# Opening loads, first columns, conversions and a weight slot of a decoder layer on eight cores, reordered

## The edit

Six things are changed. On SyncE's queue the rows of tiles 1 and 2 wait for the second weight piece in place of the fourth modulation piece, and the positions, the lambda vectors and the saves of weight pieces wait for the last quarter of tile 2's rows. The first two gate and up columns of tiles 0 and 1 are computed together, chunk by chunk of the input in four banks, as each chunk of the normalised input is written; tile 2's statistics are placed earlier. In the joint pass every second conversion is dropped and later tiles take them, at every third column in place of every fourth. The mixer's buffers are laid out anew, so that the third `wm` slot lies over tile 1's activations and its first load waits for tile 1; the clearing of `qz` moves behind tile 2. The last tile is stored in four parts in place of two.

```diff
-            for k in range(NK):
-                put(x - 0.001, "hst", "N1", t, k)      # rstd, ap alike
+            a = x - (0.001 if t == LEAD[1] else 0.07)
+            for k in range(NK):
+                put(a, "hst", "N1", t, k)
...
-        if t == LEAD[-1] and f >= 3:
+        if t == LEAD[-1] and f >= 3 and f % 2:
             put(x, "conv", conv, ("up", 1, t, f))
...
-            if f == 1 and g % 4 == 1 and conv < CONVERSIONS:
+            if f == 1 and g % 3 == 1 and conv < CONVERSIONS:
...
-                if k in (3, 7):
-                    put(x + 1.02, "store", t, k // 4)
+                if k % 2:
+                    put(x + 1.02, "store", t, k // 2)
...
         kst = sb("kst", [128, 8, 512], BF16)
-        qz = sb("qz", [128, 4, 2, 2, 256], BF16)
         lat = sb("lat", [128, 5, 512], BF16)
+        WM.append(sb("wm2", [128, 2048], BF16))
         junk = sb("junk", [128, 512], BF16)
+        qm = sb("qm", [128, 4, 512], BF16)
-        WM.append(sb("wm2", [128, 2048], BF16))
         vst = sb("vst", [128, 8, 4, VW], BF16)
-        qm = sb("qm", [128, 4, 512], BF16)
+        qz = sb("qz", [128, 4, 2, 2, 256], BF16)
...
-                    at[ring + " save", i] = at[first_reader[i]] + 0.0001
+                    at[ring + " save", i] = max(at[first_reader[i]] + 0.0001, at["x", LEAD[2]] + 0.0001)
...
+        def chunked(u):
+            return u[1] == 1 and u[2] in LEAD[:2] and u[3] == 0
...
+            elif k == "gate" and chunked(u):
+                f, t, _ = u[1:]
+                four = [(half, f, t, ff) for ff in (0, 1) for half in ("gate", "up")]
+                pe.wait_ge(*wf_landed[wf_first.get(four[1], 0)])
+                for v in four:
+                    bank_free(bank[v])
+                for kk in range(NK):
+                    pe.wait_ge(S["norm_out"], N["ap", "N1", t, kk] + 1)
+                    for v in four:
+                        c = v[3]
+                        mm = pe.matmul(out=PS[bank[v]], lhsT=wv(WF[reading[v] % 6])[:, kk, c * 128:(c + 1) * 128], rhs=u_of(f, t)[:, kk, :],
+                                       start=kk == 0, stop=kk == NK - 1)
...
-                pool.wait_ge(S["down_part"], down_count(1, LEAD[1 + u[1]], 7))
+                pool.wait_ge(S["down_part"], down_count(1, LEAD[2], 7))
...
+            def opened(sp):
+                sp.wait_ge(S["h_in"][11], 16)
...
                 if t in LEAD[1:]:
-                    sp.wait_ge(S["ada_in"][3], 16)
+                    sp.wait_ge(*landed_of["wf"][1])
...
+                opened(sp)          # ahead of pos, lam and every save of a weight piece
...
-                    sp.wait_ge(*((S["up_mm"], N["up", 1, LEAD[2], 21] + 1) if i < 2 else (S["down_part"], down_count(1, LEAD[2], 7))))
+                    sp.wait_ge(*((S["up_mm"], N["up", 1, LEAD[2], 21] + 1) if i < 2 else (S["down_part"], down_count(1, LEAD[1], 7))))
```

More of the change, by code:

```diff
@@ L181, in make_plan @@
             put(x - 0.2, "x", t)
+            a = x - (0.001 if t == LEAD[1] else 0.07)
             for k in range(NK):
-                put(x - 0.001, "hst", "N1", t, k)
-            put(x - 0.001, "rstd", "N1", t)
+                put(a, "hst", "N1", t, k)
+            put(a, "rstd", "N1", t)
             for k in range(NK):
-                put(x - 0.001, "ap", "N1", t, k)
+                put(a, "ap", "N1", t, k)
         put(x, "gate", 1, t, f)
@@ L210, in make_plan @@
     put(1.75, "lamz")
-    put(2.84, "mixinit", 0)
-    put(3.0, "mixinit", 1)
+    put(3.0, "mixinit")
     for k in range(NK):
@@ L352 @@
     "sq", "msq", "zeroed",
-    "con_in", "cm_in", "lam_in", "pos_in", "u_out", "u_in", "o_out", "o_in", "k_out", "v_store",
+    "con_in", "cm_in", "lam_in", "pos_in", "u_out", "u_in", "o_out", "o_in", "k_out", "v_store", "stored_last",
 )
@@ L687, in build @@
         kst = sb("kst", [128, 8, 512], BF16)
-        qz = sb("qz", [128, 4, 2, 2, 256], BF16)
-        lat = sb("lat", [128, 5, 512], BF16)
-        junk = sb("junk", [128, 512], BF16)
-        WM.append(sb("wm2", [128, 2048], BF16))
-        vst = sb("vst", [128, 8, 4, VW], BF16)
-        qm = sb("qm", [128, 4, 512], BF16)
+        lat = sb("lat", [128, 5, 512], BF16)
+        WM.append(sb("wm2", [128, 2048], BF16))
+        junk = sb("junk", [128, 512], BF16)
+        qm = sb("qm", [128, 4, 512], BF16)
+        vst = sb("vst", [128, 8, 4, VW], BF16)
+        qz = sb("qz", [128, 4, 2, 2, 256], BF16)
         pastK = [sb(f"pastk{i}", [128, 1536], BF16) for i in range(2)]
@@ L932, in build @@
             for i, (_, cast, keep) in enumerate(loads_of[ring]):
-                at[ring, i] = at[last_reader[ring][i - n]] + 0.0001 if i >= n else -1.85 + 0.001 * i if ring == "wf" else 2.2 if i < 2 else 2.85
+                at[ring, i] = at[last_reader[ring][i - n]] + 0.0001 if i >= n else -1.85 + 0.001 * i if ring == "wf" else 2.2 if i < 2 else 2.84
                 if keep:
-                    at[ring + " save", i] = at[first_reader[i]] + 0.0001
+                    at[ring + " save", i] = max(at[first_reader[i]] + 0.0001, at["x", LEAD[2]] + 0.0001)
         plan = sorted(at, key=lambda u: at[u])
         emptied = {}
+        def chunked(u):
+            return u[1] == 1 and u[2] in LEAD[:2] and u[3] == 0
         def tensor_part(pe, u):
@@ L947, in bank_free @@
                     pe.wait_ge(*emptied[b])
-            if u in wf_first:
+            if u in wf_first and not (k == "up" and chunked(u)):
                 pe.wait_ge(*wf_landed[wf_first[u]])
@@ L989, in tensor_part @@
                 emptied[b] = (S["rs_ln"], stat_at[u[1:]] + 1)
+            elif k == "gate" and chunked(u):
[10 more added lines that the diff above has]
+                                       start=kk == 0, stop=kk == NK - 1)
+                        if kk == NK - 1:
+                            mm.then_inc(S["gate_mm" if v[0] == "gate" else "up_mm"], 1)
+                for v in four:
+                    emptied[bank[v]] = (S["gated" if v[0] == "gate" else "act"], N[v] + 1)
+            elif k in ("gate", "up") and u[3] < 2 and chunked(("gate", u[1], u[2], 0)):
+                pass
             elif k in ("gate", "up"):
@@ L1469, in vector_part @@
                     dve.wait_ge(S["lat"], 5 * t + 3)
+                    dve.wait_ge(S["zeroed"], 1)
                     if i == 2:
@@ L1655, in gpsimd_part @@
             elif k == "mixinit":
-                pool.wait_ge(S["down_part"], down_count(1, LEAD[1 + u[1]], 7))
[L1658 to L1661, removed]
+                pool.wait_ge(S["down_part"], down_count(1, LEAD[2], 7))
+                pool.memset(qz[:], 0.0).then_inc(S["zeroed"], 1)
+                pool.memset(vst[:, :, :, 128:129], 1.0).then_inc(S["zeroed"], 1)
             elif k == "cm":
@@ L1727, in sync_part @@
                 s = slot[2, t]
+                if t == 7:
+                    sp.wait_ge(S["fin"], N["fin", t, 2 * half + 1] + 1)
+                    sp.dma_start(out=outT[t][:, 1024 * half:1024 * (half + 1)], in_=flat(H[s], slice(2 * half, 2 * half + 2))).then_inc(S["stored_last"], 16)
+                    return
                 sp.wait_ge(S["fin"], N["fin", t, 4 * half + 3] + 1)
@@ L1762, in sync_part @@
                 b, q = t // 4, t % 4
+                opened(sp)
                 sp.dma_start(out=mt[0][:].bitcast(I32), in_=pos[b:b + 1, q * 512:(q + 1) * 512].broadcast_to([128, 512])).then_inc(S["pos_in"], 16)
             elif k == "lam":
+                opened(sp)
                 sp.dma_start(out=mt[5][:, 0:256], in_=lamv).then_inc(S["lam_in"], 16)
@@ L1861, in sync_program @@
                 for half in range(2):
-                    sp.wait_ge(S["stored"][2 * s + half], 16 * sum(f == 2 and slot[f, t] == s for f, t in tiles))
+                    sp.wait_ge(S["stored"][2 * s + half], 16 * sum(f == 2 and t < 7 and slot[f, t] == s for f, t in tiles))
+            sp.wait_ge(S["stored_last"], 64)
             sp.settle()
```

## The program it belongs to

```
sh1, sc1, g1, sh2, sc2, g2, sh3, sc3, g3 = split(silu(c) @ w_ada + b_ada)     # per sequence
u = rmsnorm(h, ffn1_norm) * (1 + sc1) + sh1
h = h + 0.5 * g1 * ((silu(u @ w_gate1) * (u @ w_up1)) @ w_down1)               # d_ff 2816
u = rmsnorm(h, mix_norm) * (1 + sc2) + sh2
p = u @ w_in                                                                   # 2208 columns
od = differential attention, 4 heads (causal, rope); om = latent attention, 4 heads (causal, rope)
h = h + g2 * (concat(od, om) @ w_out)
u = rmsnorm(h, ffn2_norm) * (1 + sc3) + sh3
h = h + 0.5 * g3 * ((silu(u @ w_gate2) * (u @ w_up2)) @ w_down2)
out = rmsnorm(h, final_norm)
```

## Where the time went without the edit

| what | value |
|---|---|
| measured time, median of 3 | 2825.47 us (2823.29 to 2826.4) |
| profiled execution: its own time | 2817.93 us |
| its span on the slowest core | 2816.3 us (cores: 2792.6 to 2816.3) |
| TensorE busy | 2683.3 us, 95% |
| VectorE busy | 1567.8 us, 56% |
| ScalarE busy | 1152.0 us, 41% |
| GpSimd busy | 626.4 us, 22% |
| granted clock over the span, per core | 0.985 to 0.990 of full speed |
| chain that ended last | TensorE 79%, DMA 9%, VectorE 8% |

### Profiler output for the unedited kernel

How to read it: one execution, slowest core, us unless ns; L and a number is a source line. 1 busy time by engine, 2 the same in 40 slices (tenths; PEclk the granted TensorE clock), 3 DMA queues, 4 the chain that set the end, 5 groups by cost and what they waited for, 6 DMA issues and landing times.

```text
span 2816.3 us, 41608 instructions; the slowest of 8 cores (2792.6 to 2816.3 us)
## 1 busy us (share of the span) xinstructions
PE 2683.3 (95%) x15642; PEld 1346.3 (48%) x15642; DVE 1567.8 (56%) x3000; ACT 1152.0 (41%) x1974; POOL 626.4 (22%) x580
## 2 busy tenths in 40 slices
PE   4898997999999999999999999999999999999998
PEld 1343443444454455445555454555455545555443
DVE  3433317877756755484443787855755466334443
ACT  3411104344455365335554333354346524455221
POOL 1011117112324022311303206105022051040310
PEclk9899999999999999999999999999999999999999
DMA  9599968567959759584453564645654555345453
GB/s 202 119 158 162 177 136 244 168 176 219 246 146 269 199 167 230 173 241 153 152 202 132 193 214 156 221 148 176 215 176 148 196 178 176 126 140 193 149 187 120
DMA packets 144151, 505.66 MB, mean 180 GB/s; under 512 B 15360, under 2 KB 32128, under 8 KB 135296
## 3 DMA queue, kind: packets, MB, share of 16 engines
q1 hardware_dynamic: 131712, 441.85, 48.5%
q0 software_dynamic: 12240, 61.15, 15.2%
HBM read 484.87 MB, written 104.12 MB: 209 GB/s over the span
## 4 chain that ended last, share of the span: by engine, by line
PE 79%; DMA 9%; DVE 8%; issue 1%; ACT 1%; POOL 1%; SPq 0%; DVEq 0%; POOLq 0%; ACTq 0%
PE psall L385 79%; DMA wf<-w_ada 2%; DMA h<-xT 2%; DMA wf<-s_gu 1%; DVE nt L397 1%; DMA act<-w_ada 1%; DVE mt L397 1%; DMA wm<-s_in 1%; DMA mt<-pos 1%; DVE bt L397 1%; DVE junk L403 1%; DVE mt L415 1%; DMA wf<-w_dn 1%; DVE h L403 1%; DMA uF<-s_o 0%
## 5 line engine op out<-in xcount | busy, mean ns | idle before, releaser
L385 PE MATMUL psall<-uF,wf 128*128 128x512 bf16 x6144 | 1425.3, 383 | 31.5 <-ACT uF L391 12.2
L385 PEld LDWEIGHTS psall<-uF,wf 128*128 128x128 bf16 x6144 | 597.9, 98 | 722.3 <-issue 29.2
L391 ACT ACTIVATE pt<-psall 128x512 bf16<-128x512 f32 (+3 forms) x896 | 452.5, 559 | 403.0 <-PE psall L385 399.7
L385 PE MATMUL psall<-actv,wf 128*128 128x512 bf16 x2464 | 571.1, 380 | 4.2 <-DMA wf<-w_dn 4.2
L391 ACT ACTIVATE ft<-psall 128x512 f32<-128x512 f32 x352 | 210.1, 597 | 659.2 <-PE psall L385 657.7
L403 DVE SCALAR_TENSOR_TENSOR ft<-ft,psall 128x512 f32<-128x512 f32 x352 | 240.7, 684 | 320.1 <-ACT ft L391 318.7
L385 PEld LDWEIGHTS psall<-actv,wf 128*128 128x128 bf16 x2464 | 238.4, 98 | 267.9 <-issue 6.0
L403 DVE SCALAR_TENSOR_TENSOR h<-psall,SC,h 128x512 f32<-128x512 f32 x192 | 143.7, 749 | 369.6 <-PE psall L385 369.3
L397 DVE TENSOR_TENSOR actv<-ft,psall 128x512 bf16<-128x512 f32 x308 | 211.6, 687 | 178.3 <-PE psall L385 164.1
L397 POOL TENSOR_TENSOR sq<-h 128x512 f32<-128x512 f32 x182 | 206.9, 1137 | 327.4 <-DVE h L403 320.5
L385 PE MATMUL psall<-pastv,pt 128*128 128x129 bf16 x2304 | 223.5, 221 | 0.0
(11 more groups left out here) (108 smaller groups left out, 2048.5 us busy)
## 6 DMA issues: line engine op xcount, KB each, us to landing
wf<-s_gu SPq DMA_DIRECT2D x286, 512.0 KB, 4.8
wf<-s_dn SPq DMA_DIRECT2D x104, 512.0 KB, 4.1
wm<-s_in SPq DMA_DIRECT2D x72, 512.0 KB, 5.1
wf<-s_dn SPq DMA_DIRECT2D x52, 384.0 KB, 3.7
h<-xT SPq DMA_DIRECT2D x32, 512.0 KB, 14.6
s_h<-h SPq DMA_DIRECT2D x16, 1024.0 KB, 11.6
h<-s_h SPq DMA_DIRECT2D x32, 512.0 KB, 7.6
wf<-s_out SPq DMA_DIRECT2D x32, 512.0 KB, 4.2
```

What stands on the lines that cost most here:

```text
L385: return self.ride(self.eng.matmul(**kw))
L391: return self.ride(self.eng.activation(**kw))
```

## Forecast, written ahead of the run

The prediction took TensorE, busy 95% of the span, to bound the kernel. Its terms, 9 + 1 + 7 + 5 + 1 - 2 = 21 us saved, gave 2804.5 us, with a range of 2788 to 2819 us.

## On the chip

The kernel needs nearly the same time, 0.37% less.

The changed kernel took 2820.37 us against 2829.93 us of the kernel before, medians of 21 runs each; the ratio is 0.9963, with a 95% interval of 0.9947 to 0.9978. That is about 10 us, where 21 us were forecast; the median lies 1.4 us above the range.

A forecast was written before the change was run, and what follows sets the result against it.

The forecast's parts named there:

- the nine conversions that move fall into later tiles, where the queues have room; I charge 2 us: Later tiles: the nine moved conversions were said to find room in the queues, at a charge of 2 us.
- Half as many conversions in the joint pass: Joint pass: with about half its conversions gone, 7 of 15 us of TensorE's waits for modulation and down pieces return.
- The opening: From 64 to 102 us: 9 of TensorE's 12.6 us idle come back, and about 1 us at tile 0.
- The mixer's weight slot: First mixer: loading the third weight slot a tile earlier takes back 5 of 11.7 us of waits for mixer weights.
- The last store in four parts: End of the span: storing the last tile in four parts saves about 1 us.
- What is gained early reaches the end, if nothing takes it: Whole kernel: time gained early should reach the end nearly whole, since everything later queues behind TensorE.

## Review

### Why the prediction was right in its direction and wrong in its size

The change was forecast to save 21 us and saved about 10 (2829.93 to 2820.37 us, ratio 0.9963). The main cause: nine weight conversions (background transfers on GpSimd's queue that cast a weight piece to bf16 in scratch memory) were moved out of the joint pass into later tiles, and there they gave back all that moving them had earned. The move alone, on the kernel before, left the time where it was: the slowest core of a die, in the mean over the dies with a full clock, took 2818.9 us against 2817.1 us. The rest of the change, with the conversions where they had been, took 2805.6 us by the same measure, so it is the whole gain. Of the 11 us that are missing from the forecast, some 7 are the conversions' (forecast to gain 5 us net, measured to lose 1.8) and some 4.5 the other five parts' (forecast 16, measured 11.5). The ratios of whole executions, 0.9997 and 0.9988, each with an interval of 0.0035 to either side, are too wide to show either.

- **The failed step: "the nine conversions that move fall into later tiles, where the queues have room; I charge 2 us".** Where TensorE multiplies the latent values of a tile's mixer, the changed kernel was ahead by 22.9 us in the first mixer and by 1.3 us in the fourth (mean of eight cores). In those tiles TensorE waited 15.3 to 29.0 us in all for gate and up weights from scratch, on every core; before, 0.3 to 3.7 us. With all 33 conversions behind the joint pass cut to 64 columns at the same places these waits were zero and the lead stayed at 25 us or more on the cores with a full clock; with nine of the 33 cut, 18.1 us of it reached the last mixer. It is traffic, then, not the order of a queue. The prediction gave no row for the room, and the mean DMA share (the busy share of the transfer engines) would not have shown the lack of it: from 600 to 1130 us it was 0.76 and rose to 0.83. But in the 30 us before the longest of these waits it was 0.98, and at the same place before the change 0.99: there was no room at that moment. From 800 to 900 us the median weight load took 14.1 us from issue to landing on the core that was read, 9.1 us before the change and 6.0 us with the conversions thin.

- **Half as many conversions in the joint pass: right, and worth more than said.** 7 us were forecast of the 15 us that TensorE waited for modulation and down pieces. Moving the conversions alone gave 14.2 us by the end of the joint pass: the waits for modulation pieces (10.8 us on the core that was read) went, and the mean granted clock from 102 to 380 us, which had been 0.98, went to 1.00 in the changed kernel. The 2% are 5.6 us of these 278 us, so waits and clock together are about the size (an estimate). The wait for a down piece stayed (4.2 and 4.8 us). That the lead at the first mixer, 22.9 us, came out as the forecast had it is partly luck: the joint pass gave more than was said and the opening less.

- **The opening: right in kind, too large.** 10 us were forecast from the new order of loads and first columns, 1 of them in tile 0. At the same product behind the opening (the 160th of the gate and up columns) the mean lead of the eight cores was 4.5 us, and 7.1 us with the conversions as before; near the end of the joint pass that run still had 6.4 us. On the core that was read, tile 0 did not begin earlier: its first products started at 46.7 us instead of 44.7 us, after a wait of 6.7 us for the second weight piece; but its 64 products then ran without a stand, and the last began 1.2 us earlier (62.3 instead of 63.5 us). The last quarter of tile 1's rows landed at 67.1 us, before at 66.1 us, and the tile began at 72.1 us, before at 72.8 us: no gain or loss of note, as was said. With its chunks in four banks its 64 products, from the first start to the last, took 17.2 us instead of 18.8 us. Tile 2 began at 91.6 us instead of 97.2 us, but its chunks were then spaced by waits of up to 1.9 us, so that the start was not all gain; over the window from 64 to 102 us TensorE stood idle 13.0 us, before 12.6 us, of which 9 were forecast to come back.

- **The mixer's weight slot: right in direction.** 5 us were forecast from loading the third slot a tile earlier; the lead grew by 3.4 us between the joint pass and the first mixer with the conversions as before (6.4 to 9.8 us). On the core that was read the waits for these weights grew in the changed kernel (11.7 to 16.0 us), but one core misleads here: the mean of the eight cores fell from 9.6 to 6.6 us, and to 6.2 us with the conversions as before, which is as much as the lead grew.

- **The last store in four parts: right.** From VectorE's end to the end of the span it was 4.4 us, then 3.0 us; about 1 us was forecast.

- **What is gained early reaches the end, if nothing takes it: right.** With the conversions put back a lead of 9.8 us at the first mixer was 9.1 us at the last; with all late ones cut to 64 columns 25.4 us were 26.7 us, on the cores with a full clock.

Still open is how the loss divides between the number of late conversions and their places. Up to the third mixer's mark the changed kernel had issued 21 late conversions where the kernel before had 18 (on the core that was read), and 12.0 of the 26.0 us were gone already. The same 33 conversions one column later lost 14.9 us instead of 26.0 us up to the last mixer. With 24 at every fourth column nothing was lost in four tiles, and the nine others in the fifth tile cost 13.5 us. Open, too, is what a kernel without the loss would take as a whole: with all late conversions cut, the slowest core of a die with a full clock took 2782.1 us against 2817.1 us, but the ratio of whole executions was 0.9973 (0.9936 to 1.001). In the traced execution of that kernel two other cores were granted 0.91 of the full clock from 102 to 380 us and had lost the lead by the end of the joint pass; what lowered their clock no run shows.

The Trainium skill, "DMA: Bandwidth & Descriptors", section "Issuing engines are not separate DMA queues", says that transfers started by the scalar, sync or gpsimd engine all end up on the same 16 DMA engines and interleave. The runs here agree: from 800 to 900 us, on the core that was read, SyncE's weight loads took 14.1 us in the median beside GpSimd's whole conversions and 6.0 us beside thin ones.

### What to carry to other kernels

Background traffic that is moved has to be priced where it lands, by the time from issue to landing of the loads that the main engine waits for, not by a mean DMA share: here a mean share of 0.76, which hid stretches at 0.99, had room for 24 conversions and not for 33. When one change both earns early and moves work later, mark the same instruction in both traces tile by tile; the lead of 22.9 us that shrinks to 1.3 us names the tiles that gave it back. And run the moved part alone: of a change of six parts, one was worth nothing. A wait that differs much from core to core, as that for the mixer's weights did, is read as a mean over the cores.

### What was not expected

- The loss is steep. 24 late conversions lost 0.7 us of lead over the whole kernel; 33 lost 26.0 us (22.9 us ahead at the first mixer, 3.1 us behind at the last), in one execution each, of which the second was a long one.
- A shift by a single column changed the loss from 26.0 us to 14.9 us.
- The conversions cost the joint pass more than their waits: 14.2 us came back where the waits for modulation pieces were 10.8 us, with the granted clock from 102 to 380 us at 0.98 before and 1.00 after.
- The longest wait in the later tiles fell where the transfer engines had been full all along: 0.99 busy at 271 GB/s before the change, 0.98 at 274 GB/s after it.
